# Second layer: order of the gate and value slots, banks of the scores, keys on GpSimd, splits in halves

**Profile.** The page is one execution under the profiler, slowest core; times in us unless marked ns, Lnnn a source line. Parts: engine busy times, 40 slices in busy tenths (PEclk is TensorE's granted clock), DMA queues, the critical chain, the costliest instruction groups (busy, mean ns, idle before and its releaser), DMA issues.

```text
span 824.4 us, 9619 instructions; the slowest of 8 cores (822.2 to 824.4 us)
## 1 busy us (share of the span) xinstructions
PE 799.7 (97%) x3848; PEld 668.9 (81%) x3848; DVE 474.0 (57%) x629; ACT 380.1 (46%) x508; POOL 115.3 (14%) x131
## 2 busy tenths in 40 slices
PE   8999999999899999999999999999999899999996
PEld 6788878888688888888888888887887798778885
DVE  4774358887554333324442233345669896689984
ACT  4533258776434222231112222233355786787773
POOL 2202044444121111110000110121110010000001
PEclk9999999999999999999999999999999999999999
DMA  8423220103842222222232222222234147989990
GB/s 230 168 101 119 88 92 10 52 1 81 290 179 91 103 82 94 103 77 102 103 112 93 102 103 103 76 72 108 69 130 144 42 159 248 309 274 336 343 345 27
DMA packets 17900, 110.48 MB, mean 134 GB/s; under 512 B 2112, under 2 KB 2624, under 8 KB 5696
## 3 DMA queue, kind: packets, MB, share of 16 engines
q1 hardware_dynamic: 17856, 109.87, 39.0%
HBM read 109.34 MB, written 0.52 MB: 133 GB/s over the span
## 4 chain that ended last, share of the span: by engine, by line
PE 86%; DVE 6%; ACT 4%; issue 2%; DMA 1%; SPq 0%; DVEq 0%; ACTq 0%
PE bank L354 85%; DVE w_lo L1215 2%; DMA xT<-in_x 1%; ACT w_hi L786 1%; DVE w_lo L1255 1%; PE bank L540 0%; DVE ht L1228 0%; PE bank L500 0%; PE bank L741 0%; SPq L321 0%; ACT w_hi L840 0%; DVE own_lo L1661 0%; PE bank L683 0%; ACT lg L1024 0%; ACT hA_hi L831 0%
## 5 line engine op out<-in xcount | busy, mean ns | idle before, releaser
L1215 DVE TENSOR_TENSOR w_lo<-raw,w_hi 128x2048 fp32r<-128x2048 f32 (+1 forms) x97 | 217.0, 2256 | 138.7 <-ACT w_hi L786 138.7
L786 ACT CAST w_hi<-raw 128x2048 fp32r<-128x2048 f32 (+1 forms) x99 | 183.3, 1874 | 78.9 <-PE bank L354 78.8
L354 PE MATMUL bank<-hB_hi,w_hi 128*128 128x512 f32 x392 | 153.7, 392 | 0.0
L354 PE MATMUL bank<-hB_lo,w_hi 128*128 128x512 f32 x392 | 152.5, 389 | 0.0
L354 PE MATMUL bank<-hB_hi,w_lo 128*128 128x512 f32 x384 | 149.4, 389 | 0.0
L989 ACT ACTIVATE silu<-silu 128x512 f32<-128x512 f32 x22 | 13.9, 632 | 166.0 <-DVE silu L1466 166.0
L354 PEld LDWEIGHTS bank<-hB_lo,w_hi 128*128 128x128 f32 x392 | 73.6, 188 | 15.4 <-issue 0.2
L354 PEld LDWEIGHTS bank<-hB_hi,w_hi 128*128 128x128 f32 x392 | 73.6, 188 | 15.3 <-issue 0.2
L354 PE MATMUL bank<-hA_hi,w_hi 128*128 128x512 f32 x200 | 78.8, 394 | 5.9 <-POOL hA_lo L1748 2.3
L354 PEld LDWEIGHTS bank<-hB_hi,w_lo 128*128 128x128 f32 x384 | 72.1, 188 | 14.9
L354 PE MATMUL bank<-hA_hi,w_lo 128*128 128x512 f32 x200 | 77.9, 390 | 0.0
(11 more groups left out here) (231 smaller groups left out, 1310.3 us busy)
## 6 DMA issues: line engine op xcount, KB each, us to landing
raw<-in_w SPq DMA_DIRECT2D x95, 1024.0 KB, 5.1
xT<-in_x SPq DMA_DIRECT2D x7, 512.0 KB, 8.6
raw<-in_w SPq DMA_DIRECT2D x6, 256.0 KB, 8.9
raw<-in_w_gate SPq DMA_DIRECT2D x2, 512.0 KB, 6.8
raw<-in_w SPq DMA_DIRECT2D x2, 512.0 KB, 3.5
raw<-in_w SPq DMA_DIRECT2D x4, 128.0 KB, 3.5
xT<-in_x SPq DMA_DIRECT2D x2, 256.0 KB, 5.9
w_a<-in_a SPq DMA_DIRECT2D x1, 512.0 KB, 3.6
```

Source lines behind the costliest of these rows:

```text
L354: return nc.tensor.matmul(out, lhsT, rhs, start=start, stop=stop)
L786: S.copy(w_hi[at][:, 0:w], raw[i][:, 0:w]).then_inc(w_hi_ready, 1)
L1215: V.tensor_tensor(w_lo[at][:, 0:w], raw[i][:, 0:w], w_hi[at][:, 0:w].bitcast(F32), ALU.subtract).then_inc(w_lo_ready, 1)
```

**Starting point.**

| what | before |
|---|---|
| median of 3 runs | 830.51 us (827.27 to 918.39) |
| the profiled execution: its time, its span | 826.51 us, 824.4 us |
| TensorE busy in the span | 799.7 us (97%) |
| VectorE, ScalarE, GpSimd busy | 474.0, 380.1, 115.3 us (57%, 46%, 14%) |
| read from HBM over the span | 109.34 MB, 133 GB/s |

**Reference program.**

```python
def _gla_scan(q, k, v, lg):
    # S_t = diag(alpha_t) S_(t-1) + k_t v_t^T, o_t = q_t S_t, in chunks
    def step(S, inp):
        qc, kc, vc, gc = inp
        bc = jnp.cumsum(gc, axis=-2)
        qe = qc * jnp.exp(bc)
        ke = kc * jnp.exp(-bc)
        a = jnp.where(causal, jnp.einsum('bhtd,bhjd->bhtj', qe, ke), 0.0)
        o = jnp.einsum('bhtd,bhdv->bhtv', qe, S) + jnp.einsum('bhtj,bhjv->bhtv', a, vc)
        ...

def _gla_mixer(h, w_in, w_a2, b_a, head_g, w_out):
    q, k, v, r, a_f, a_b = jnp.split(h @ w_in, ...)
    lg_f = jax.nn.log_sigmoid(a_f @ w_a2[0] + b_a[0]) / GLA_TAU      # lg_b likewise
    os_ = _rmsnorm(o_f + o_b, head_g)                                # both directions
    y = _merge_heads(os_) * jax.nn.silu(r)
    return y @ w_out

# trunk, for each layer: x = x + mixer(norm(x)); x = x + swiglu(norm(x)); at the end norm(x)
```

**Patch.** The value slots of heads 2 and 3 (AT_V1[1]) and the last gate slots (AT_R1[1]) change places in the stream, on all engines, and the ring of 8 raw buffers begins one slot later. The scores of the four heads go to banks 2, 3, 0 and 7 instead of 0, 7, 0 and 7, and their waits change with them; the own scores and the first heads' output move within TensorE's order. GpSimd picks the own keys and scales all keys (head by head, where VectorE did it for two heads at once). ScalarE does the first half of the pick of own_hi and own_lo. Many splits move in the orders of ScalarE and VectorE, and several of VectorE's are cut into two halves with short steps between.

```diff
 ...
-AT_V1, AT_R1 = (56, 60), (58, 62)
-IN_STREAM = {AT_V1[1] + i: S_V1 + 2 + i for i in range(2)} | {AT_R1[0] + i: S_R1 + i for i in range(2)}
+AT_V1, AT_R1 = (56, 62), (58, 60)
+IN_STREAM = {AT_V1[1] + i: S_V1 + 2 + i for i in range(2)} | {AT_R1[0] + i: S_R1 + i for i in range(4)}
 ...
-S_DEEP = AT_R1[1] + 1
+S_DEEP = S_OUT1
 ...
-W_AT = places(((0, (0, 1)), (S_Q1, (2, 1, 0)), (AT_V1[0], (3, 1, 0, 5)), (S_OUT1, (4, 3, 1, 2, 0, 5))))
+W_AT = places(((0, (0, 1)), (S_Q1, (2, 1, 0)), (AT_V1[0], (1, 0, 3, 1, 0, 5, 3, 1)), (S_OUT1, (4, 0, 5, 3, 1, 2))))
 def slot_width(n):
 ...
+S_BANKS = (2, 3, 0, 7)
 ...
+        own_first, own_k_step, kd_step = sem("own_first"), sem("own_k_step"), sem("kd_step")
 ...
             def own_scores(h):
 ...
-                    pe.wait_ge(*((z_taken, NH) if h == 2 else (at_lo_ready, 1)))
+                    pe.wait_ge(z_taken, NH)
 ...
             def all_scores(h):
 ...
-                pe.wait_ge(kd_ready, h // 2 + 1)
-                if h == 0:
-                    pe.wait_ge(z_taken, NH)
+                pe.wait_ge(kd_ready, h + 1)
 ...
+                if h == 1:
+                    pe.wait_ge(a_taken, 1)
                 if h >= 2:
-                    pe.wait_ge(at_lo_ready, h - 1)
+                    pe.wait_ge(z_taken, NH)
 ...
-                    out = bank[(0, 7)[h % 2]][:, t * P:(t + 1) * P]
+                    out = bank[S_BANKS[h]][:, t * P:(t + 1) * P]
 ...
-                       between={3: [do(own_scores, 0)], 4: [do(own_scores, 1)], 6: [do(all_scores, 0)],
+                       between={2: [do(own_scores, 0)], 4: [do(own_scores, 1)], 6: [do(all_scores, 0)],
 ...
             for c in range(KC):
 ...
-                if c == 3:
-                    own_scores(2)
-                    own_scores(3)
+            heads_output(0, 0)
+            own_scores(2)
+            own_scores(3)
+            heads_output(0, 1)
 ...
-            heads_output(0, 0)
-            heads_output(0, 1)
 ...
             for c in range(KC):
 ...
+            r_gate(1)
+            turn_own(0, 0, y_tok)
             heads_output(1, 0)
-            turn_own(0, 0, y_tok)
             heads_output(1, 1)
-            r_gate(1)
 ...
-                elif n == AT_V1[0]:
+                elif n == AT_R1[0]:
 ...
-                elif n == AT_R1[0] + 1:
+                elif n == AT_R1[1] + 1:
 ...
-                elif n == S_OUT1 + 3:
+                elif n == S_OUT1 + 5:
 ...
-            def softplus(h, between=None):
+            def softplus(h, after=((), ())):
 ...
-                for g in (h, h + 1):
+                for i, g in enumerate((h, h + 1)):
+                    for own in after[i]:
+                        take_own_scores(own)
 ...
-                    if g == h and between is not None:
-                        between()
             def exponentials(h):
 ...
             def scores_high(h):
 ...
-                S.copy(at_hi_lo[h // 2][0][:, :, h % 2, :], bank[(0, 7)[h % 2]][:, :].rearrange("p (t n) -> p t n", t=TT)
+                S.copy(at_hi_lo[h // 2][0][:, :, h % 2, :], bank[S_BANKS[h]][:, :].rearrange("p (t n) -> p t n", t=TT)
 ...
             def gathered_high(pair, c):
 ...
+                if pair == 1 and c == 0:
+                    act.wait_ge(slot_done, AT_V1[0] + 2)
 ...
             def take_r(cb):
 ...
+            act.wait_ge(slot_done, S_DN[1] + DN)
+            act.wait_ge(h_hi_ready, 3 * KC)
+            S.mul(own_hi[:, :, :], hB_hi[:, :, 0:P].bitcast(F32), s0).then_inc(own_first, 1)
             split(S_Q1)
+            act.wait_ge(h_lo_ready, 3 * KC)
+            S.mul(own_lo[:, :, :], hB_lo[:, :, 0:P].bitcast(F32), s0).then_inc(own_first, 1)
 ...
-            def first_own_scores():
-                take_own_scores(0)
-                take_own_scores(1)
-            softplus(2, first_own_scores)
+            split(AT_V1[0])
+            softplus(2, ((0,), (1,)))
 ...
+            split(AT_V1[0] + 1)
 ...
+            gathered_high(0, 1)
             exponentials(3)
-            for c in range(1, KC):
+            for c in range(2, KC):
                 gathered_high(0, c)
-                if c == 3:
-                    split(AT_V1[0])
-                if c == 4:
-                    take_own_scores(2)
-                    take_own_scores(3)
-                if c == 5:
-                    split(AT_V1[0] + 1)
-                if c == 7:
-                    split(AT_R1[0])
+            split(AT_R1[0])
+            take_own_scores(2)
+            take_own_scores(3)
+            split(AT_R1[0] + 1)
+            own_heads(0)
+            split(AT_R1[1])
 ...
-            split(AT_R1[0] + 1)
-            split(AT_V1[1])
-            own_heads(0)
-            split(AT_V1[1] + 1)
+            split(AT_R1[1] + 1)
             for c in range(KC):
 ...
-                    split(AT_R1[1])
-                if c == 2:
-                    take_r(0)
-                    log_exp_table()
-                if c == 4:
-                    split(AT_R1[1] + 1)
+                    split(AT_V1[1])
+                if c == 3:
+                    split(AT_V1[1] + 1)
             split(S_OUT1)
+            silu_table()
+            take_r(0)
             split(S_OUT1 + 1)
+            take_r(1)
+            log_exp_table()
+            own_high(0, 0)
+            split(S_OUT1 + 2)
             own_heads(1)
-            split(S_OUT1 + 2)
-            own_high(0, 0)
             split(S_OUT1 + 3)
-            silu_table()
-            take_r(1)
+            own_high(0, 1)
             split(S_FFN1)
-            own_high(0, 1)
             split(S_FFN1 + 1)
-            log_exp_table()
-            split(S_FFN1 + 2)
 ...
+            split(S_FFN1 + 2)
 ...
-            def pick_f32r(out, src, done):
-                V.tensor_scalar(out[:, :, :], src[:, :, 0:P].bitcast(F32), s0, None, ALU.mult).then_inc(own_step, 1)
-                own_steps[0] += 1
-                dve.wait_ge(own_step, own_steps[0])
-                V.scalar_tensor_tensor(out=out[:, :, :], in0=src[:, :, P:2 * P].bitcast(F32), scalar=s1,
-                                       in1=out[:, :, :].bitcast(F32), op0=ALU.mult, op1=ALU.add).then_inc(done, 1)
 ...
             def take_x(c):
 ...
-            def own_keys(pair):
-                hs = slice(2 * pair, 2 * pair + 2)
-                dve.wait_ge(k_taken, 2 * pair + 2)
-                pick(k_own[:, hs, :], k_all[:, hs, 0:P], k_all[:, hs, P:2 * P], own_k)
             def scaled(h):
 ...
-            def keys_scaled(pair):
-                hs = slice(2 * pair, 2 * pair + 2)
-                dve.wait_ge(e_ready, 2 * pair + 2)
-                for t, own_tile in ((0, s1), (1, s0)):
-                    ts = slice(t * P, (t + 1) * P)
-                    V.scalar_tensor_tensor(out=lg[:, hs, ts], in0=lg[:, hs, ts], scalar=own_tile, in1=k_all[:, hs, ts],
-                                           op0=ALU.mult, op1=ALU.mult)
-                V.tensor_tensor(lg[:, hs, 2 * P:T], lg[:, hs, 2 * P:T], k_all[:, hs, 2 * P:T], ALU.mult
-                                ).then_inc(kd_ready, 1)
+            def split_half(n, part):
+                dve.wait_ge(w_hi_ready, n + 1)
+                cs, i, at = slice(part * SLOT // 2, (part + 1) * SLOT // 2), RAW_AT[n][0], W_AT[n][0]
+                ins = V.tensor_tensor(w_lo[at][:, cs], raw[i][:, cs], w_hi[at][:, cs].bitcast(F32), ALU.subtract)
+                if part:
+                    ins.then_inc(w_lo_ready, 1)
 ...
-            pick_f32r(own_hi, hB_hi, own_parts)
-            pick_f32r(own_lo, hB_lo, own_parts)
+            for i, (own_part, part) in enumerate(((own_hi, hB_hi), (own_lo, hB_lo))):
+                dve.wait_ge(own_first, i + 1)
+                V.scalar_tensor_tensor(out=own_part[:, :, :], in0=part[:, :, P:2 * P].bitcast(F32), scalar=s1,
+                                       in1=own_part[:, :, :].bitcast(F32), op0=ALU.mult, op1=ALU.add
+                                       ).then_inc(own_parts, 1)
 ...
+            split_half(S_Q1 + 1, 0)
 ...
-            split(S_Q1 + 1)
+            split_half(S_Q1 + 1, 1)
 ...
+            sums(0)
             split(S_K1[1])
-            sums(0)
             sums(1)
-            own_keys(0)
             scaled(0)
+            split(AT_V1[0])
             scaled(1)
-            keys_scaled(0)
 ...
-            own_gates(1)
-            sums(2)
             def scores_low(h):
 ...
-                V.tensor_tensor(lo[:, :, h % 2, :], bank[(0, 7)[h % 2]][:, :].rearrange("p (t n) -> p t n", t=TT),
+                V.tensor_tensor(lo[:, :, h % 2, :], bank[S_BANKS[h]][:, :].rearrange("p (t n) -> p t n", t=TT),
 ...
             def gathered_low(pair, c):
 ...
+            own_gates(1)
+            sums(2)
+            gathered_low(0, 0)
+            gathered_low(0, 1)
             sums(3)
+            gathered_low(0, 2)
             take_k(1)
-            own_keys(1)
-            gathered_low(0, 0)
+            gathered_low(0, 3)
             scaled(2)
```

(78 more changed lines are left out.)

**Estimate beforehand.** From about 640 us on TensorE was taken to bound the kernel except for 8.5 us of waits; gains of 1.2, 0.4, 1.4, 0.7 and 1.0 us sum to 4.7 us, giving 823.5 us, range 817 to 830.5.

**After the run.** Change in run time: +2.8%.

The kernel with the change took 852.52 us (median of 4 runs, 851.48 to 872.35) against 829.48 us before (median of 4, one run more than in the table above): the ratio is 1.0283, 95% interval 1.0247 to 1.0318, so it is slower, by 23.0 us between the medians. The profiled execution took 852.19 us with a span of 850.5 us.

A forecast was written before the change was run, and what follows sets the result against it.

The forecast's parts named there:

- The sum: Gains forecast on TensorE's waits from about 640 us on, 4.7 us in all out of 8.5 us waited.
- a lead won earlier lasts only if the weights start earlier too; I expect most of it to last: Last feed-forward stage: TensorE never waits, DMA share already 0.99; most of the earlier gain expected to last, no separate size.
- The log gates: TensorE's 1.7 us wait until every z bank is read: goes with new score banks, partly returns; -1.2 us.
- The g_lo wait: Second gather, TensorE's 1.9 us wait: ScalarE has no Silu or table load left, VectorE splits in halves; -1.4 us.
- The y_tok wait: TensorE's 1.7 us wait: y_tok no longer waits for the gate, one slot alone covers last heads' squares; -0.7 us.
- At_lo: TensorE's 1.4 us wait mostly stays, as the same two evictions still follow the last score; -0.4 us.
- own_lo: TensorE's 1.8 us wait, shortened by short steps ahead of the half splits; -1.0 us.
- The strongest way to slower: GpSimd's keys and masks late for both head pairs, stream starving the last stage: some 848 us; slower given chance 0.03.

**Why the prediction was wrong.**

The prediction was 823.5 us (817 to 830.5) from 4.7 us of TensorE's waits removed (which makes its base 828.2 us; it names none); the changed kernel took 852.5 us, 23 us more than before. The sum held gains alone: the start of the ring and VectorE's order around the first gather stood in it at nothing. These are the two causes; put back each alone and both together, they explain the whole within the noise.

The main cause is one constant in the ring of raw weight buffers. The change moved the start of the ring of 8 buffers from slot 63 to slot 64, and since every ring starts at buffer 0, slot 64 was given the buffer that slot 63 had just been loaded into. Its load waited 29.7 us for slot 63 to be split, all later loads stood behind it in the one queue, and no weights arrived between 690 and 708 us. In the chain of work that ended last the loads take 8% of the span, against 1% before. With the start put back to 63 alone the cores' median span fell from 848.4 to 834.4 us; with the kernel of before started one slot late, and nothing else changed, it rose from 823.1 to 836.2 us.

The second cause is VectorE's order around the first gather (the scores times the normed input): a split ahead of the second head's keys and queries, and the gates and sums of heads 2 and 3 behind the low part of the scores of heads 0 and 1. With that order put back alone the span fell from 848.4 to 838.2 us. With both put back the kernel took 828.32 us, 1.0008 times before (0.9963 to 1.0053).

Of the 26.1 us by which the profiled spans differ, 16.1 us are longer waits of TensorE (24.6 us from 640 us on, 8.5 us before). The rest fits the granted clock: 0.83 to 0.97 from 640 to 690 us, 0.85 and 0.81 from 710 to 730 us and 0.57 from 836 to 840 us, where before it was 1.00 in TensorE's work from 640 us on. One minus the clock, times each stretch, gives some 10 us, an estimate on the high side, as TensorE stood still in part of these stretches.

Point by point, with the names of the waits: g_lo is the low part of the gathered input, y_tok the heads' output times the gate, at_lo the low part of the scores, own_lo the low part of the own tile's activations.

- The step that failed with the largest cost is "a lead won earlier lasts only if the weights start earlier too; I expect most of it to last". It named the right condition and never followed a slot to its buffer: the line S_DEEP = S_OUT1 is in the diff, and 63 and 64 in the same buffer can be counted from it. Slot 64 was loaded 33 us later (at 707.9 us; before, at 675 us), which cost the wait of 6.9 us for y_tok, 3.3 us in the last stage, and more at a lowered clock behind both (0.81 from 720 to 730 us, 0.57 from 836 to 840 us).
- The second step that failed is a term left at nothing without a reason: VectorE's new order around the first gather, which cost 10.2 us of span.
- The log gates, forecast at -1.2 us: their wait of 1.7 us went, and a wait of 2.3 us for the scaled queries of head 1 came, behind a split that VectorE now does first.
- The g_lo wait, forecast at -1.4 us: in the second gather it did go (1.9 us to none), as forecast. In the first gather, which the forecast passed over, 7.5 us came in.
- The y_tok wait, forecast at -0.7 us: 1.7 us became 6.9 us through the late weights; with the ring in step it is gone, so the move of the gate slots does what was expected and more.
- At_lo, forecast at -0.4 us, stayed at 1.4 us; own_lo, forecast at -1.0 us, went from 1.8 to 1.5 us, with 1.4 us for a split behind it.
- The sum of 4.7 us would not have come even without the two faults: with both put back the waits from 640 us on are 7.6 us against 8.5 us, and the time is that of before. The wait for the log gates came back nearly whole at at_lo (3.0 us instead of 1.4): TensorE gets there sooner, and VectorE's gates and sums of heads 2 and 3 still stand ahead of it. The rest of the change, banks, halved splits, GpSimd's keys and ScalarE's half of the picks among it, is worth nothing measurable together; no part of it but the keys was tried alone.
- The strongest way to slower was told as GpSimd's keys coming late, with the last stage starving, at 848 us. The starving came, by another route; the keys did not: taken from GpSimd once ring and order were put back, they changed the span by 0.9 us (824.1 to 823.2). That 848 us lies near the measured 852.5 us is chance. In the changed kernel the same move gave 5 to 7 us; VectorE's order there stood 2.4 us waiting for GpSimd's pick.

How much of the second cause is waiting and how much the lower clock that followed was not tried apart. The waits up to the first gather's end were 11.2 us against 3.1 us before.

**What to carry to other kernels.**

Where slots go through rings of buffers, a change of order or of the start of a ring has to be followed slot by slot to its buffer: the ring is safe by its semaphores either way, but a restart out of step gives the next load the newest buffer instead of the oldest, and one late load in a queue that goes in order stops all that follow. A step that is moved on an engine with a fixed order must be asked what the other engine's next short step waits for: here the exponentials waited for sums placed behind a wait. When a large rearrangement comes out slower, put its parts back one at a time and look whether they add up.

**What was not expected of the hardware.**

GpSimd and VectorE stretch each other's instructions. In the changed kernel a split that began 0.47 us after a GpSimd product took 2.97 us instead of 2.28 us. In the kernel with ring and order put back GpSimd's 128x512 product took 3.43 us beside 1.30 us for the same shape at a quiet time, and a 128x128 sum 2.48 us beside 0.46 us (start, us, operation; a VectorE split of the same kernel below):

```profile
646.60 3.43 POOL L1805 TENSOR_TENSOR lg<-lg,k_all 128x512 f32<-128x512 f32 x1
...
670.43 1.30 POOL L1805 TENSOR_TENSOR lg<-lg,k_all 128x512 f32<-128x512 f32 x1
...
677.12 0.46 POOL L1813 TENSOR_TENSOR sq_sum<-sq_sum 128x128 f32<-128x128 f32 x1
...
678.16 2.48 POOL L1813 TENSOR_TENSOR sq_sum<-sq_sum 128x128 f32<-128x128 f32 x1
```

```profile
646.59 2.29 DVE L1213 TENSOR_TENSOR w_lo<-raw,w_hi 128x2048 fp32r<-128x2048 f32 x1 [1.04 <-ACT w_hi L787]
...
678.04 2.29 DVE L1213 TENSOR_TENSOR w_lo<-raw,w_hi 128x2048 fp32r<-128x2048 f32 x1 [1.40 <-ACT w_hi L787]
```

The excess, 2.13 and 2.02 us, is close to the one split that began just before (2.29 us). The Trainium skill, "SBUF — State Buffer", section "SBUF: two separate sides", says that the port pair of VectorE and GpSimd is an exclusive lock, held for the whole instruction of whoever starts first, also where a VectorE operation has two SBUF inputs, as the splits here do, and the GpSimd operation reads SBUF. The trace agrees: a GpSimd instruction that starts 0.01 to 0.12 us behind a split ends about when its own time has been added to the split's.

TensorE's granted clock fell after waits of a few microseconds: in the changed kernel the stretch from 660 to 670 us, with TensorE busy 7.53 of 10 us and a wait of 2.45 us in it, was granted 0.83, a mixture of the levels 2.4 and 1.2 GHz; before, the same stretch, busy 9.99 us, was granted 1.00. The gather's matmuls took 308 to 324 ns from 640 to 690 us instead of 282 to 292 ns. Behind the changed kernel's last wait of 3.29 us the clock was 0.57 from 836 to 840 us, close to the lower level, and 128x512 matmuls began 0.43 us apart; from 840 us on, at 1.00, 0.23 us apart. Before, with waits of 1.7 and 1.4 us in it, the stretch from 640 to 660 us was granted 1.00.
